# Two norms of a transformer block, applied before and after the products instead of ahead of them

**Profile.** One profiled execution on the slowest core, in us unless ns is written; L12 is line 12 of the kernel. 1 busy time (PEld: TensorE's weight loads), 2 busy tenths in 40 slices (PEclk: granted clock), 3 DMA queues, 4 the chain that ended last, 5 costly groups with the idle time before them and its releaser, 6 DMA issues. The chain is left out here.

```text
span 1895.8 us, 20726 instructions
## 1 busy us (share of the span) xinstructions
PE 1686.3 (89%) x7778; PEld 1320.3 (70%) x7778; DVE 888.7 (47%) x1407; ACT 495.2 (26%) x941; POOL 1003.5 (53%) x945
## 2 busy tenths in 40 slices
PE   4999798998979969999998699999887699999995
PEld 2778676766758747778876487666564388888884
DVE  7684754298682471231215862765366521111114
ACT  2201222303241120123443412433444410000011
POOL 2756653355716526758870345222373157677672
PEclk8999898898999979999998799999897799999997
DMA  9355311024213022424544532101221012322211
GB/s 357 151 194 191 103 62 64 23 82 165 76 45 113 22 109 91 150 84 155 187 154 182 212 100 89 45 24 45 67 82 53 22 67 89 111 89 92 109 67 45
DMA packets 32695, 197.55 MB, mean 104 GB/s; under 512 B 3735, under 2 KB 7591, under 8 KB 10964
## 3 DMA queue, kind: packets, MB, share of 16 engines
q1 hardware_dynamic: 26040, 179.57, 26.0%
q10 hardware_dynamic: 5836, 14.03, 2.3%
q0 software_dynamic: 720, 2.62, 0.4%
HBM read 190.90 MB, written 7.66 MB: 105 GB/s over the span
## 5 line engine op out<-in xcount | busy, mean ns | idle before, releaser
L2429 POOL TENSOR_TENSOR b_wlo<-b_raw,b_whi 128x512 fp32r<-128x512 f32 x516 | 703.9, 1371 | 69.2 <-ACT b_whi L1469 34.0
L2423 POOL TENSOR_SCALAR b_whi<-b_raw 128x512 fp32r<-128x512 f32 x420 | 304.9, 726 | 787.3 <-PE ps L436 602.2
L434 PE MATMUL ps<-b_hhi,b_whi 128*128 128x512 f32 (+1 forms) x1128 | 456.6, 405 | 28.6 <-DVE b_hlo L1684 15.5
L435 PE MATMUL ps<-b_hlo,b_whi 128*128 128x512 f32 (+1 forms) x1128 | 448.4, 398 | 0.0
L436 PE MATMUL ps<-b_hhi,b_wlo 128*128 128x512 f32 (+1 forms) x1128 | 447.1, 396 | 0.0
L434 PEld LDWEIGHTS ps<-b_hhi,b_whi 128*128 128x128 f32 x1128 | 218.6, 194 | 92.8 <-issue 45.2
L436 PEld LDWEIGHTS ps<-b_hhi,b_wlo 128*128 128x128 f32 x1128 | 218.5, 194 | 46.6
L435 PEld LDWEIGHTS ps<-b_hlo,b_whi 128*128 128x128 f32 x1128 | 218.7, 194 | 44.5 <-issue 0.7
L1217 ACT ACTIVATE b_arena<-ps 128x512 f32<-128x512 f32 (+6 forms) x126 | 68.2, 545 | 400.0 <-PE ps L436 323.7
L434 PE MATMUL ps<-b_ahi,b_whi 128*128 128x512 f32 x416 | 166.2, 400 | 4.5 <-DVE b_alo L1684 3.6
L435 PE MATMUL ps<-b_alo,b_whi 128*128 128x512 f32 x416 | 163.7, 394 | 0.0
(11 more groups left out here) (322 smaller groups left out, 2098.6 us busy)
## 6 DMA issues: line engine op xcount, KB each, us to landing
b_raw<-in_stream SPq DMA_DIRECT2D x165, 1024.0 KB, 4.8
bias_near<-bias_vectors ACTq DMA_DIRECT2D x1, 2298.0 KB
b_x<-in_xT SPq DMA_DIRECT2D x1, 2048.0 KB, 13.6
b_x<-in_xT ACTq DMA_DIRECT2D x1, 2048.0 KB, 7.7
h_tokens<-b_y ACTq DMA_DIRECT2D x1, 2048.0 KB, 11.7
b_arena<-in_cw ACTq DMA_DIRECT2D x1, 2048.0 KB, 7.2
out<-b_x SPq DMA_DIRECT2D x8, 256.0 KB, 2.0
bias_compressed<-bias_vectors ACTq DMA_DIRECT2D x1, 1024.0 KB
```

Source lines behind the costliest of these rows:

```text
L434: pe.matmul(o, ahi_, bhi_, start=start, stop=False)
L435: pe.matmul(o, ahi_, blo_, start=False, stop=False)
L2423: nc.gpsimd.tensor_scalar(whi[:, s, c], raw[:, r, c], 1.0, 1.0, ALU.mult, ALU.mult)\
L2429: nc.gpsimd.tensor_tensor(wlo[:, s, c], raw[:, r, c], whi[:, s, c].bitcast(F32), ALU.subtract)\
```

**Starting point.**

| what | us |
| --- | --- |
| time before, median of 3 runs (lowest to highest) | 1890.35 (1886.65 to 1897.05) |
| the profiled execution's own time | 1897.58 |
| its span | 1895.8 |
| TensorE busy (PE) | 1686.3, 89% of the span |
| GpSimd busy (POOL) | 1003.5, 53% |
| VectorE busy (DVE) | 888.7, 47% |
| ScalarE busy (ACT) | 495.2, 26% |

**Reference program.**

```python
def rmsnorm(x, g):
    xf = x.astype(jnp.float32)
    y = xf * lax.rsqrt(jnp.mean(xf * xf, axis=-1, keepdims=True) + RMS_EPS)
    return (y * g.astype(jnp.float32)).astype(x.dtype)

def memory_attention(h, mem_n, wq, wkv, wo):
    ...
    q = (h @ wq).reshape(B, S, MEM_HEADS, MEM_HEAD_DIM)
    ...
    lg = jnp.einsum('bshd,bmhd->bhsm', q, k).astype(jnp.float32) * (MEM_HEAD_DIM ** -0.5)
    ...

def swiglu(h, wg, wu, wd):
    return (jax.nn.silu(h @ wg) * (h @ wu)) @ wd

def second_block(...):
        ...
        x = x + rmsnorm(h, norms[l, 1])
        h = memory_attention(rmsnorm(x, norms[l, 2]), rmsnorm(mem, mem_norm[l]),
                             mem_wq[l], mem_wkv[l], mem_wo[l])
        x = x + rmsnorm(h, norms[l, 3])
        h = swiglu(rmsnorm(x, norms[l, 4]), ffn_wg[l], ffn_wu[l], ffn_wd[l])
        x = x + rmsnorm(h, norms[l, 5])
```

**Modification.** The products of the two norms are taken from slices that have had only the feature weight multiplied in (ScalarE's hi and VectorE's lo do it, `gain`). Each slice is split as soon as its residual is added, inside the residual loop. TensorE runs all products of a slice (two tiles for the memory queries, four for the feed-forward) and behind them that slice's ones matmul of the sum of squares. The factor of each token is multiplied in when the products leave PSUM: by VectorE, in the memory queries together with the 0.125, and in the feed-forward for each gate and each up tile, with the gate's SiLU between. Before, ScalarE read the gate from PSUM with SiLU and VectorE multiplied it with the up product.

```diff
+            def linear_summed(outs, tile_of, hi, lo, split_key, sum_key, ahead=None):
+
+                o, first, used = {}, here["piece"] + 1, {}
+                if ahead:
+                    ahead(0)
+                for key, frees in outs:
+                    o[key] = open_bank(key, frees)
+                total = open_bank(sum_key, "mean_square_read")
+                for k in range(KD):
+                    if ahead and k + 1 < KD:
+                        ahead(k + 1)
+                    pe.wait_ge(sem("lo"), SPLITS[split_key] + k + 1)
+                    for i, (key, _) in enumerate(outs):
+                        n, t = tile_of(k, i)
+                        here["piece"] = first + n
+                        if t % PART == 0:
+                            split_part(t // PART)
+                        slot, c = (first + n) % SPLIT_SLOTS, t * P
+                        ins = three(o[key], whi[:, slot, c:c + P], wlo[:, slot, c:c + P],
+                                    hi[:, k, :], lo[:, k, :], k == 0, k == KD - 1)
+                        used[n] = used.get(n, 0) + 1
+                        keys = [key] if k == KD - 1 else []
+                        if used[n] == PIECE:
+                            piece_over(ins, *keys)
+                        elif keys:
+                            mark(ins, *keys)
+                    pe.wait_ge(sem("squares"), len(squares) + 1)
+                    ins = pe.matmul(total, ones, sq[len(squares) % 2], start=k == 0, stop=k == KD - 1)
+                    mark(ins, *([sum_key] if k == KD - 1 else []))
+                    squares.append(marks[0])
+
+            def by_tiles(k, i):
+
+                return i // 2, (i % 2) * KD + k
...
             linear_tokens("memv", 256, hhi, hlo, "memv_read", nt=2)
-            norm_sum("sum_n2", KD)
-            linear("memq", range(2), KD, hhi, hlo, 0, "memq_read", "n2")
+            linear_summed([(("memq", m), "memq_read") for m in range(2)], by_tiles, ahi, alo, "n2", "sum_n2")
...
 
-            norm_sum("sum_n4", KD)
+            linear_summed([((("fg", 0), 0), "fg_read"), ((("fg", 0), 1), "fg_read"),
+                           ((("fu", 0), 0), "fu_read"), ((("fu", 0), 1), "fu_read")], by_tiles, hhi, hlo, "n4", "sum_n4")
             for g, nt in enumerate(FFN_TILES):
-                for m in range(0, nt, 2):
-                    linear(("fg", g), range(m, m + 2), KD, hhi, hlo, 0, "silu_read", "n4" if g == 0 and m == 0 else None)
+                for m in range(0 if g else 2, nt, 2):
+                    linear(("fg", g), range(m, m + 2), KD, hhi, hlo, 0, "fg_read")
                     linear(("fu", g), range(m, m + 2), KD, hhi, hlo, 0, "fu_read")
...
                 if bias is None:
-                    run(nc.scalar.activation(dst, src, ACT.Copy), "hi")
+                    run(nc.scalar.activation(dst, src, ACT.Copy, scale=gain), "hi")
...
             rstd_of("sum_w2", D)
-            for T in range(2):
-                evacuate(("memv", T), mv_[:, T, :], "memv_read", w=MEM)
-            squares_of(KD, lambda k: X[:, k, :], ("res1", 1))
+            for k in range(KD):
+                hi_of("n2", k, ahi[:, k, :], src=X[:, k, :], ready=("res1", k + 1), gain=col("norms", 16 + k))
+                squares_of(1, lambda _: X[:, k, :])
+                if k == 2:
+                    for T in range(2):
+                        evacuate(("memv", T), mv_[:, T, :], "memv_read", w=MEM)
             rstd_of("sum_n2", D)
-            for k in range(KD):
-                hi_of("n2", k, hhi[:, k, :], free=("memv", 1))
-            for m in range(2):
-                evacuate(("memq", m), mq[:, m, :], "memq_read", scale=0.125)
...
             rstd_of("sum_mo", D)
-            squares_of(KD, lambda k: X[:, k, :], ("res3", 1))
+            for k in range(KD):
+                hi_of("n4", k, hhi[:, k, :], src=X[:, k, :], ready=("res3", k + 1), gain=col("norms", 32 + k))
+                squares_of(1, lambda _: X[:, k, :])
             rstd_of("sum_n4", D)
-            for k in range(KD):
-                hi_of("n4", k, hhi[:, k, :])
+            table[0] = None
             n = 0
             for g, nt in enumerate(FFN_TILES):
-                for m in range(nt):
-                    if n < 2:
-                        act.wait_ge(sem("slot_act"), acts_by(3, EPG - 1))
-                    else:
-                        act.wait_ge(sem("fu_read"), n - 1)
-                    evacuate((("fg", g), m), sil[n % 2], "silu_read", ACT.Silu)
-                    hi_of(f"ffn{g}", m, ahi[:, m, :], ready=("fu_read", n + 1),
-                          free=(("fd", g - 1), 7) if g else None)
-                    n += 1
+                for m in range(0, nt, 2):
+                    for i in (n, n + 1):
+                        act.wait_ge(sem("fg_read"), i + 1)
+                        run(nc.scalar.activation(sil[i % 2], sil[i % 2], ACT.Silu), "ffn_silu")
+                    for i in range(2):
+                        hi_of(f"ffn{g}", m + i, ahi[:, m + i, :], ready=("gated", n + 1),
+                              free=(("fd", g - 1), 7) if g else None)
+                        n += 1
...
+                if gain is not None:
+                    run(V.scalar_tensor_tensor(dst, src, gain, hi32, op0=ALU.mult, op1=ALU.subtract), "lo")
...
-            def residual(n, name):
+            def residual(n, name, then=None):
 
                 wait_rstd()
                 for k in range(KD):
...
                     run(V.scalar_tensor_tensor(t, Y[:, k, :], col("norms", 8 * n + k), rstd, op0=ALU.mult, op1=ALU.mult),
                         "rstd_used" if k == KD - 1 else "step")
                     run(V.tensor_tensor(X[:, k, :], X[:, k, :], t, ALU.add), name)
+                    if then and k:
+                        then(k - 1)
+                if then:
+                    then(KD - 1)
 
             wait_rstd()
             split("mem", KD, normed(KD, lambda k: memx[:, k, :], lambda k: col("mem_norm", k), MEM), hhi, hlo, w=MEM)
             for k in range(KD):
                 add_squares_behind("sum_w2", k)
-            residual(1, "res1")
+            residual(1, "res1",
+                     lambda k: lo_of("n2", k, alo[:, k, :], ahi[:, k, :], X[:, k, :], gain=norm_gain(2)(k)))
             wait_rstd()
-            split("n2", KD, normed(KD, lambda k: X[:, k, :], norm_gain(2)), hhi, hlo)
+            for m in range(2):
+                finished(dve, ("memq", m))
+                run(V.scalar_tensor_tensor(mq[:, m, :], bank(("memq", m)), 0.125, rstd, op0=ALU.mult, op1=ALU.mult),
+                    "memq_read")
+            run(V.memset(small[:, 360:361], 0.0), "rstd_used")
 
             pair_attention(units3, "mem")
             for k in range(2):
                 lo_of("mo", k, alo[:, k, :], ahi[:, k, :], om[:, k, :])
             for k in range(KD):
                 add_squares_behind("sum_mo", k)
-            residual(3, "res3")
+            residual(3, "res3",
+                     lambda k: lo_of("n4", k, hlo[:, k, :], hhi[:, k, :], X[:, k, :], gain=norm_gain(4)(k)))
             wait_rstd()
-            split("n4", KD, normed(KD, lambda k: X[:, k, :], norm_gain(4)), hhi, hlo)
-            done_tiles = [0]
+            done_tiles = 0
             for g, nt in enumerate(FFN_TILES):
-                def gated2(i, dst, g=g):
-                    finished(dve, (("fu", g), i))
-                    n = done_tiles[0]
-                    done_tiles[0] += 1
-                    dve.wait_ge(sem("silu_read"), 2 * EPG + n + 1)
-                    run(V.tensor_tensor(dst, bank((("fu", g), i)), sil[n % 2], ALU.mult), "fu_read")
-
-                split(f"ffn{g}", nt, gated2, ahi, alo)
+                def ffn_lo(i, g=g):
+                    lo_of(f"ffn{g}", i, alo[:, i, :], ahi[:, i, :])
+
+                for m in range(0, nt, 2):
+                    for i in range(2):
+                        finished(dve, (("fg", g), m + i))
+                        run(V.tensor_tensor(sil[i], bank((("fg", g), m + i)), rstd, ALU.mult), "fg_read")
+                    for i in range(2):
+                        act_in = tmp[(SPLITS[f"ffn{g}"] + m + i) % 2]
+                        finished(dve, (("fu", g), m + i))
+                        run(V.tensor_tensor(act_in, bank((("fu", g), m + i)), rstd, ALU.mult), "fu_read")
+                        done_tiles += 1
+                        dve.wait_ge(sem("ffn_silu"), done_tiles)
+                        run(V.tensor_tensor(act_in, act_in, sil[i], ALU.mult), "gated")
+                        if m + i:
+                            ffn_lo(m + i - 1)
+                ffn_lo(nt - 1)
+                if g == len(FFN_TILES) - 1:
+                    run(V.memset(small[:, 360:361], 0.0), "rstd_used")
```

More of the change, by code:

```diff
@@ L509, in norm_sum, with by_rows @@
                     squares.append(marks[0])
+            def linear_summed(outs, tile_of, hi, lo, split_key, sum_key, ahead=None):
[29 more added lines that the diff above has]
```

(14 more changed lines are left out.)

**Predicted.** At both places a serial chain from residual to products was taken to leave TensorE idle or slow. Wins of 6 us (queries) and 7 us (feed-forward), 13 less 2 given back, made 11 us: forecast 1879.5 us, range 1871 to 1889.

**Outcome.** The kernel needs nearly the same time, 0.42% less.

With the change the kernel takes 1884.11 us (median), the one before 1893.85 us in the same comparison: a ratio of 0.9958, 95% interval 0.9941 to 0.9975, which is 8.0 us less (4.7 to 11.2); the medians themselves lie 9.7 us apart. The two profiled spans, 1895.8 and 1878.3 us, differ by more, and part of that is not the change's: VectorE's first residual operation ahead of the memory queries comes at 1407.04 before and at 1400.25 after, behind code that is the same in both. So all lengths are counted from it on. Each kernel was profiled once.

A forecast was written before the change was run, and what follows sets the result against it.

The forecast's parts named there:

- Memory queries: Norm ahead of the memory queries: last slice estimated at 1437, queries ready at 1443 instead of 1449, 6 us won.
- Feed-forward: Feed-forward start: first split about 1498.5, 96 products and eight sums done by 1530.5 instead of near 1537.5, 7 us won.
- Given back: Feed-forward: last group's wait for its last tile grows by 1 to 2, weight pieces free late up to 1; 2 us.
- The way to slower: Feed-forward: extra VectorE passes slow GpSimd's splits, weights reach TensorE late, query loop stays slowed; about 1901 us, slower 0.05.

**Why the forecast held, and where its steps were off.**

The forecast was 1879.5 us, some 11 us less than before; measured were 8.0 us less (4.7 to 11.2), and the traces give 10.7 over the changed stretches. The ratio, 0.42% faster, falls into the outcome that was given 0.39, within 0.5%, and not into the likeliest one, faster by more (0.56). That the sum of the steps, 11 us, came so close to the traces is in part luck: three steps came out better than forecast, by 0.7, 0.7 and 0.8 us, and behind the queries, where no loss had been put down, 2.6 us were lost.

**The cause.** The kernel is faster because the products now run inside the residual loops, in which VectorE adds the residual slice by slice. With everything else of the change kept but the sums put first and the products held back until all eight slices were split, both wins were gone: 41.89 us from the residual to the attention logits (41.98 before the change, 35.24 with it), 44.88 from the residual to the 97th feed-forward product (44.54 before, 36.81 with it), and the whole kernel 1.0017 of before (0.9993 to 1.0041). Multiplying the token factor in behind the products is what allows the overlap; without overlap it wins nothing, as VectorE's added pass per slice takes more than the shorter chain gives: the first product then started 30.00 us after the residual's start (27.97 before the change) and 21.37 (20.04). Both places count: with the change at the queries alone the kernel took 0.9973 of before (0.9948 to 0.9998), with that at the feed-forward alone 0.9970 (0.9946 to 0.9993).

**Memory queries: forecast 6 us won, 6.74 found.** VectorE's work on a slice, residual and split, beside GpSimd's weight splits was put at 4.4 us, every pass of one kind at its slow time. In the trace slow and less slow passes alternate, 1.65 and 0.99, whichever operation it is, so a slice of three takes 4.04 on average (three such pairs and six gaps of 0.02 to 0.03 for two slices), and the last slice was split 28.3 us after the loop's start where about 30 were forecast. From there to the logits it took 6.9 us, where 6 had been put down for products, sum, factor and evacuations. With the change at the queries alone the same code won 5.28 us, as some of its products ran at the lower clock.

The Trainium skill's page "SBUF — State Buffer", section "Who interferes with whom", says that a VectorE instruction with two SBUF inputs contends with a GpSimd instruction that reads SBUF. The trace agrees: VectorE's passes in the residual loop took 1.65 and 0.99 beside the splits and 0.76 and 0.70 behind them, while the new evacuations, with one input from PSUM, took 0.70 each beside a split.

**The step that failed: the attention was taken to be as long as before.** It became 2.1 us longer, 26.93 against 24.83. Before, 48 dense products ran to 0.69 us ahead of the logits; now TensorE is idle for 2.95 us ahead of them, during factor and evacuations, and the granted clock was 0.53 over the first 11 us of the attention (before, 0.79 over the first 7.5), nearly the lower of its two levels (1.2 of 2.4 GHz). Groups of eight value matmuls took 1.05 us where they take 0.66 at the full clock. With twelve unused matmuls put into that gap the attention went back to 24.68 us, though GpSimd's splits still ran beside it. The Trainium skill's page "TensorE: Matmul & The Clock Gate", section "Part 1: The HAM clock gate", says that the throttled state is the default and that activity releases it. The runs with a filled and an empty gap agree. So the queries netted 4.2 us (6.74 less 2.10 and 0.49 behind it), not 6.

**Feed-forward: forecast 7 us won, 7.7 found.** The first product started 6.08 us after the residual's start, as forecast (6.05). The 96 products and eight sums then took 30.7 us, where 32 had been put down: with 0.23 and 0.86 at the full clock, and 0.43 for most of the first seven products, the slow start cost about 1.7 us and not 3.

**Given back: forecast 2 us, 1.2 found in the feed-forward.** The last group of hidden tiles now waits for its last tile: the stretch from the 97th feed-forward product to the last became 338.80 us from 337.62, and 1.06 of these 1.18 us stand behind the last up product, where TensorE did not wait before. The late release of the two weight slots cost nothing, for product 97 started 0.06 us behind the last sum: the sum, 0.86 us, covered GpSimd's next split. With the sums ahead of the products instead, product 97 waited 0.93 us for that split.

**The way to slower did not come.** It was that the added VectorE passes slow GpSimd's splits until TensorE is starved of weights. GpSimd's splits took as long as before beside them (1.06 and 1.58 us), and TensorE was fed all through the feed-forward: the whole lengthening of that stretch, 1.18 us, also stood in the kernel with the feed-forward changed alone (1.14), nearly all of it at the last group's wait.

**What to carry to other kernels.**

A factor that is the same for all features of a token can be multiplied in behind a product; what that buys is not the shorter chain but that the products may start before the sum is known, so look for a loop that they can run inside, and count the passes added to it. Then look at what stands behind the product: here evacuations that now wait for the factor left TensorE idle for 2.95 us just ahead of the next stage, and that stage ran its first 11 us near the lower clock. A shorter wait need not do so: with the products held back, 0.94 us of idle time were followed by 7.5 us at the full clock. Compare two profiles stretch by stretch from a common event; here the start of the changed code moved by 14 us between kernels that were the same up to it, and even the same code took 35.24 and 36.70 us to the logits in two profiles.

**What the hardware showed that was not expected.**

Beside GpSimd's splits VectorE's passes took 1.65 and 0.99 us in turn and GpSimd's two operations 1.06 and 1.58, whether VectorE had two or three passes per slice: GpSimd's time for a part of a piece was 2.7 us either way. More VectorE work therefore did not slow GpSimd down further here; it only stayed longer beside it.

An idle time of 2.95 us on TensorE was followed by 11 us at a granted clock of 0.53, and the attention took 2.1 us longer; filling the idle time with twelve unused matmuls brought 2.2 us of the attention back. In that profile the feed-forward's start was 1.4 us slower (38.22 against 36.81 to its 97th product, at granted clocks of 0.84 and 0.88), so only part was kept; why its clock rose later there stays open.
